# A decoder layer on eight cores: an earlier product on VectorE, full attention steps between masked ones, and a finer wait before the down projection

### What does this kernel compute?

```python
proj = xn @ w_in                                    # 2720 columns
# retention, in chunks of 128 tokens
scores = einsum('bnchd,bnmhd->bnhcm', qc, kc) * D
inner  = einsum('bnhcm,bnmhe->bnche', scores, vc)
cross  = einsum('bnchd,nbhde->bnche', qc, R_prev) * xi
ret_out = silu(rg) * head_groupnorm(inner + cross, ret_gn_w)
# MLA, causal: 8 heads, 96 features in q and k, 64 in v
s = einsum('bhqd,bhkd->bhqk', qi, kt) * scale
s = where(kpos <= qpos, s, -1e30)
mla_out = einsum('bhqk,bhkd->bhqd', softmax(s), vt)
mix = concatenate([ret_out, mla_out]) @ w_o
h  = x + rmsnorm(mix)
ff = (silu(hn @ w_gate) * (hn @ w_up)) @ w_down      # D_FF = 2816 = 22 * 128
h  = h + rmsnorm(ff)
out = h + rmsnorm(p @ w_ple_proj) * sigmoid(h @ w_ple_gate + b)
```

### Which lines change?

1. In stage 1 VectorE computes `probabilities` (scores times the causal mask) of the group before ahead of its `key_rope`, and so ahead of the rotary products of position 3; before, both came ahead of it.
2. In a run of the attention each of the six masked steps is followed by one full step, as long as there are full steps. The runs of query group 0 have none and stay as they were. The units stay at their step numbers.
3. TensorE no longer waits for all 22 activations of a quarter before the down projection. Its first matmul waits for 20 of them, and the matmuls of pieces 20 and 21 for the last two.

```diff
@@ dve_stage1, group c
             values(c, 0)
             if c >= 1:
                 latent_norm(c - 1)
+                probabilities(c - 1)
                 key_rope(c - 1)
             turn_products(c, 1)
-            if c >= 1:
-                probabilities(c - 1)
             values(c, 1)
@@ dve_stage1, after the last group
         latent_norm(NCH - 1)
+        probabilities(NCH - 1)
         key_rope(NCH - 1)
-        probabilities(NCH - 1)
@@ the list of attention steps
                 b0 = 16 * g
-                steps += [(p_, g, a, (b0, b0 + 1), 512), (p_, g, a, (b0 + 2, b0 + 3), 512),
-                          (p_, g, a, (b0 + 4, b0 + 5), 384), (p_, g, a, (b0 + 6, b0 + 7), 384),
-                          (p_, g, a, tuple(range(b0 + 8, b0 + 12)), 256), (p_, g, a, tuple(range(b0 + 12, b0 + 16)), 128)]
-                for k in range(4 * g - 1, -1, -1):
-                    steps += [(p_, g, a, (4 * k, 4 * k + 1), 512), (p_, g, a, (4 * k + 2, 4 * k + 3), 512)]
+                near = [(p_, g, a, (b0, b0 + 1), 512), (p_, g, a, (b0 + 2, b0 + 3), 512),
+                        (p_, g, a, (b0 + 4, b0 + 5), 384), (p_, g, a, (b0 + 6, b0 + 7), 384),
+                        (p_, g, a, tuple(range(b0 + 8, b0 + 12)), 256), (p_, g, a, tuple(range(b0 + 12, b0 + 16)), 128)]
+                far = [(p_, g, a, (4 * k + i, 4 * k + i + 1), 512) for k in range(4 * g - 1, -1, -1) for i in (0, 2)]
+                for i, s in enumerate(near):
+                    steps.append(s)
+                    steps += far[i:i + 1]
+                steps += far[len(near):]
@@ pe_stage3, quarter q
-            e.wait_ge(v_act, (q + 1) * NFC)
             for b in range(4):
...
                     for fc in range(NFC):
+                        if b == 0 and half == 0 and fc in (0, NFC - 2, NFC - 1):
+                            e.wait_ge(v_act, q * NFC + max(fc + 1, NFC - 2))
                         ins = e.matmul(banks[4 + 2 * (b % 2) + half], lhsT=ACTT[fc][:, own(b)], rhs=WD2[fc // 2][:, fc % 2, c], start=(fc == 0), stop=(fc == NFC - 1))
```

### Where does the old version spend its time?

One profiled execution on the slowest core, in us unless ns is written; L12 is line 12 of the kernel. 1 busy time (PEld: TensorE's weight loads), 2 busy tenths in 40 slices (PEclk: granted clock), 3 DMA queues, 4 the chain that ended last, 5 costly groups with the idle time before them and its releaser, 6 DMA issues.

```text
span 1778.7 us, 29776 instructions; the slowest of 8 cores (1772.1 to 1778.7 us)
## 1 busy us (share of the span) xinstructions
PE 1648.9 (93%) x9280; PEld 796.3 (45%) x9280; DVE 915.3 (51%) x1767; ACT 976.3 (55%) x1466; POOL 360.2 (20%) x457
## 2 busy tenths in 40 slices
PE   3899999999979999999999999979999999999998
PEld 1455555555544444445444433433444444444443
DVE  2677767777657647647556613883112121121276
ACT  4545454454468898898889899762121111121354
POOL 2445555555451000000000100001020010100222
PEclk9999999999989999999999999999999999999999
DMA  9744434434220000000000293468220020212654
GB/s 275 202 108 119 119 100 122 113 110 119 36 36 1 1 1 1 1 1 1 1 1 1 34 174 67 176 245 174 58 84 12 36 83 1 83 36 58 169 175 144
DMA packets 39798, 145.85 MB, mean 82 GB/s; under 512 B 4192, under 2 KB 4576, under 8 KB 36448
## 3 DMA queue, kind: packets, MB, share of 16 engines
q1 hardware_dynamic: 28800, 102.99, 16.8%
q0 software_dynamic: 10848, 40.97, 13.8%
HBM read 156.59 MB, written 28.31 MB: 104 GB/s over the span
## 4 chain that ended last, share of the span: by engine, by line
PE 70%; DVE 10%; ACT 8%; issue 6%; DMA 3%; POOL 2%; DVEq 0%; ACTq 0%; SPq 0%; POOLq 0%
PE ps L284 13%; PE ps L1047 10%; PE ps L1409 9%; PE ps L1385 9%; PE ps L1387 8%; PE ps L1034 6%; PE ps L1032 5%; ACT arena L1077 5%; PE ps L1422 3%; DMA arena<-w_in 2%; DVE arena L600 2%; PE ps L973 1%; PE ps L969 1%; DVE arena L571 1%; POOL arena L771 1%
## 5 line engine op out<-in xcount | busy, mean ns | idle before, releaser
L1077 ACT ACTIVATE arena<-ps 128x1024 bf16<-128x1024 f32 (+1 forms) x576 | 533.3, 974 | 70.9 <-PE ps L1032 38.8
L284 PE MATMUL ps<-arena 128*128 128x512 bf16 (+2 forms) x1920 | 387.1, 354 | 34.1 <-ACT arena L426 29.9
L1047 PE MATMUL ps<-arena 128*128 128x512 bf16 (+3 forms) x1280 | 332.8, 350 | 13.6 <-DVE arena L1162 13.4
L284 PEld LDWEIGHTS ps<-arena 128*128 128x128 bf16 x1920 | 181.7, 97 | 190.0 <-issue 44.0
L1471 ACT ACTIVATE arena<-ps 128x512 f32<-128x512 f32 x88 | 52.5, 597 | 243.8 <-PE ps L1387 243.8
L1555 DVE TENSOR_TENSOR arena<-arena,ps 128x512 bf16<-128x512 f32 x88 | 60.4, 688 | 239.2 <-ACT arena L1471 239.0
L1047 PEld LDWEIGHTS ps<-arena 128*128 128x128 bf16 x1280 | 117.0, 97 | 140.6 <-issue 33.8
L1032 PE MATMUL ps<-arena 96*128 96x512 bf16 (+3 forms) x640 | 167.5, 352 | 9.9 <-ACT arena L1077 4.5
L1385 PE MATMUL ps<-arena 128*128 128x512 bf16 x704 | 170.2, 384 | 3.9 <-DVE arena L1555 3.9
L1034 PE MATMUL ps<-arena 128*128 128x512 bf16 (+3 forms) x640 | 164.1, 346 | 7.1 <-ACT arena L1077 4.9
L1387 PE MATMUL ps<-arena 128*128 128x512 bf16 x704 | 168.3, 380 | 0.0
(11 more groups left out here) (201 smaller groups left out, 2131.4 us busy)
## 6 DMA issues: line engine op xcount, KB each, us to landing
arena<-x_all SPq DMA_DIRECT2D x80, 512.0 KB, 3.4
arena<-xt_all POOLq DMA_DIRECT2D x16, 1024.0 KB, 9.8
hs<-arena SPq DMA_DIRECT2D x32, 512.0 KB, 3.3
arena<-hs SPq DMA_DIRECT2D x32, 512.0 KB, 4.6
arena<-w_in SPq DMA_DIRECT2D x8, 1024.0 KB, 15.7
out<-arena SPq DMA_DIRECT2D x16, 512.0 KB, 3.0
arena<-w_gate POOLq DMA_DIRECT2D x8, 704.0 KB, 25.3
arena<-w_up POOLq DMA_DIRECT2D x8, 704.0 KB, 30.6
```

Of the source, the lines that this page charges most:

```text
L284: ins = e.matmul(pbank(c, pos)[:, 0:ncol], lhsT=XT[c % 2][:, kc, slot * 128:(slot + 1) * 128], rhs=w_in3[:, kc, c0:c0 + ncol], start=(kc = ...
L1047: ins = e.matmul(ACC[run(t) % 2][:, 512 - w:512], lhsT=VV[:, blk, 64 * a:64 * a + 128], rhs=pr[:, j, :], start=(first(t) and j == 0), stop ...
L1077: e.activation(out=prob_view(t), in_=score_view(t), func=AF.Exp).then_inc(a_ex, 1)
```

### What were the times without the change?

| | |
|---|---|
| median of 3 runs | 1780.6 us (lowest 1780.41) |
| the profiled execution, its own time | 1780.37 us |
| its span on the slowest core | 1778.7 us |
| spans of the eight cores | 1772.1 to 1778.7 us |
| TensorE busy (PE) | 1648.9 us, 93% of the span |
| VectorE busy (DVE) | 915.3 us, 51% |
| ScalarE busy (ACT) | 976.3 us, 55% |
| GpSimd busy (POOL) | 360.2 us, 20% |
| chain that ended last | PE 70%, DVE 10%, ACT 8%, issue 6%, DMA 3%, POOL 2% |

### What did the forecast say?

TensorE was taken to bound stages 1 and 3, ScalarE's exponentials the attention, with TensorE where units are mixed in. 1780.6 - 20 - 7 - 6 = 1747.6, so 1748 us; 8 in 10 between 1739 and 1760.

### What happened to the run time?

New time over old: 0.9867, so faster.

The changed kernel takes 1757.7 us (median of 4 runs, lowest 1756.5) against 1781.6 us before in the same comparison: 24.0 us less, a ratio of 0.9867 with a 95% interval of 0.985 to 0.9885. Each of these two medians takes in one execution in the chip's slower state (1934.4 us before, 1873.1 us after); the ratio is that of the fast executions, whose medians are 1780.6 and 1757.1 us, 23.5 us apart.

What follows compares the result with a forecast made beforehand.

Steps and rivals of the forecast that it cites:

- Stage 1, forecast -20 us: TensorE's 1.45 us wait for masked scores in 15 groups vanishes, 21.9 us; late bank frees cost 2 us; net minus 20.
- Stage 3, forecast -7 us: Before the down projection, four TensorE waits of 1.8 us are covered by 20 matmuls needing only earlier pieces: minus 7 us.
- The attention, forecast -6 us: Full steps between masks give VectorE time for copying finished sums: at most 10 us over 24 runs; net minus 6.
- ScalarE's 0.40 us of idle time: In the attention, ScalarE, which counts, idles only 0.40 us where VectorE copies finished sums between two masks.
- take some back: In the attention, the division's 0.95 us reciprocals now fall between masks, beside unit copies in places, reducing the gain.
- The way that was named for a slower kernel: In attention VectorE falls behind; 12 dividing runs lose 1 us at five step pairs, 60 us: about 1814; slower 0.02.

### Why the prediction held, and where its steps were off

The forecast was 1748 us, between 1739 and 1760, by three terms: 20 us less in stage 1, 7 less in stage 3 and 6 less in the attention. Measured were 1757.7 us, 24.0 us less than 1781.6 before. The main cause of the gain is the wait that vanished in stage 1: there VectorE's multiplication of the retention scores by the causal mask now comes ahead of the key rotation, and the attention starts 18.8 us earlier. The two terms of stages 1 and 3 came as forecast. The third did not, and it is nearly all of the miss of 10 us.

**Stage 1, forecast -20 us, measured -18.8.** The forecast said that TensorE's wait of 1.45 us per group, 21.9 us in all, would vanish, and that ScalarE's copy, now behind a later key rotation, would free a bank 0.1 to 0.2 us too late in each group. Both came so: after the change TensorE has no wait for these scores, and a new wait of 2.8 us in 15 places stands for the estimated 2 us. 21.9 less 2.8 is 19.1. With this part of the change alone, on cores 0 to 3, the attention starts at 500.4 in place of 519.6 us, and the span is 16.7 us shorter (1759.8 against 1776.5 us before on the same cores).

**Stage 3, forecast -7 us, measured -7.2.** The four waits of 1.8 us ahead of the down projection, 7.1 us, are gone, since 20 of its 22 matmuls of the first half can run before the last two activations are there. Two kernels that differ in this wait alone (both with the change of stage 1, neither with the new order) took 1776.0 and 1768.8 us, 7.1 us apart.

**The attention, forecast -6 us, measured +3.2.** This step failed. It took TensorE's 13.4 us of waits for masks as mostly waits at the start of a run, where VectorE copies the finished sums between two masks, and it expected that a full step between the masks would give those waits back. It was right that such a wait reaches the end, and wrong about what stood ahead of the masks. For each wait of TensorE for a mask, this is the operation of VectorE just ahead of that mask (us of waits in total, slowest core, read from the timelines):

| ahead of the mask | before | after |
|---|---|---|
| copies of finished sums | 1.8 | 0.6 |
| rotated queries of a later run (a unit) | 5.1 | 5.9 |
| other unit copies | 1.7 | 2.3 |
| divisions (reciprocals, product) | 4.8 | 11.8 |

- The waits that the new order was to remove were 1.8 us and not most of 13.4, and they fell by 1.2. One of the largest before (timeline, core 3) stands behind the rotated queries (L1102), and the sums (L1141) are copied after it:

```profile
744.00 0.68 DVE L1102 TENSOR_TENSOR arena<-arena 32x512 bf16<-32x512 f32 x1
744.71 0.70 DVE L1162 TENSOR_TENSOR arena<-arena 128x256 bf16<-128x256 bf16 x3
...
745.15 0.59 PE L1047 MATMUL ps<-arena 128*128 128x512 bf16 x2 [1.31 <-DVE arena L1162]
...
745.44 0.69 DVE L1141 COPY arena<-ps 64x512 f32<-64x512 f32 x1
```

- ScalarE's 0.40 us of idle time behind the last masked step of a run was not the price of a mask. Head pair 1, query group 3, head b has no wait of TensorE for a mask and takes 32.33 us; with all masks left out it takes 32.32 us, and the 0.40 us are still there. The exponential ahead of it has half the columns.
- The masks' price is found where TensorE waits for them. With all masks left out the attention took 589.7 us in the old order and 603.8 with them, a price of 14.1 us for 13.3 us of waits on core 1. The ten runs that have such waits lost 13.9 us of it, the other 22 runs 0.3. With the new order the price was 18.3 us (606.6 less 588.3).
- The divisions are what made the new order slower. It puts their five pieces (reciprocals of 0.95 us among them) between the masks, and TensorE's waits behind them grew by 7.0 us. The forecast named this ("take some back") and left some 4 us for it out of at most 10; it took the whole gain and 3 us more. Without masks the new order was 1.4 us shorter than the old one; with the divisions held back behind the masked steps it was 3.6 us shorter (594.4 against 598.0 us of attention). So the order itself gains, and its collision with the divisions is what loses: shown by these two pairs of kernels.
- The way that was named for a slower kernel, VectorE falling behind with divisions and copies of projections between the masks, is the mechanism that acted. Its size was far off: 60 us were named for 12 runs at 5 us each. Only 11 runs with full steps have divisions, since nothing is finished before the first, and the largest loss in one of them was 1.9 us (pair 3, group 3, head a, 35.0 to 36.9 us; against the old order with the other two parts of the change, 36.0 us, it is 0.9).

That the total came inside the range owes to the range being wide enough for a third term of the wrong sign, and not to that term.

What stays open: about 0.8 us that the run of pair 0, group 3, head b lost with the new order. It has no divisions, and the copies of the projections of later keys, values and queries, which VectorE makes between the steps, may be the cause. The same copies stand ahead of the masks in three head a runs of query group 2, which took 4.4 us less in total without masks; no kernel moved them. And on a chip whose cores 4 to 7 had a granted clock of 0.975, the slowest core showed only part of the gain of stage 1 (10.7 us by the medians, where cores 0 to 3 showed 16.7); why the clock of that die was lower was not looked into.

The Trainium skill, page "Perfetto Trace Analysis", section "Optimization Strategies", says to speed up those engines that block the critical path when the matmul engine stands idle. The traces agree: in stages 1 and 3, 29.0 us of TensorE's waits went and 2.8 us came, for 26.0 us of time, and in the attention 13.3 us of its waits for masks were worth 14.1 us when the masks were left out.

The Trainium skill, page "VectorE: DVE Perf Modes", section "Walkthrough: the 8-slice pipeline in each mode", says that a reciprocal runs as an iterative divide with a repeat count of 8. This case's trace agrees in kind: a reciprocal of 128 columns took 0.95 us and a copy of 512 columns 0.69, which is 7.4 against 1.3 ns a column with each instruction's fixed time in it; no run here tests the count of 8. That makes one reciprocal as long as three to four masks of 0.23 to 0.29 us, and it is why its place in VectorE's program matters.

### What carries over to other kernels?

A wait that stands once per group, always at the same place and with its engine otherwise busy, is worth nearly its full sum when the producer can be moved up: look at what the producer's engine does just before it, and at which bank or buffer those displaced operations free. Before crediting a sum of short waits to a change, look up for each of them which operation stood ahead of the awaited one, and count only those that the change moves away: here 1.8 of 13.4 us. Leaving the awaited operation out altogether tells run by run what the waits are worth. And when urgent short operations are spread over more steps, check what long work of the same engine was waiting for those steps: here the divisions came in between, and one condition that held them back was worth 12 us, half as much as the whole change.

### What did the runs show that I had not expected?

- The length of the attention hardly differs from one comparison and one core to another: 602.7 to 604.5 us on the 24 cores of three kernels with the old order. Within one of them the spans of the eight cores differ by 17.4 us (1748.8 to 1766.2, with granted clocks of 0.983 to 0.972), and the attention by 1.8. A stage's length, read from the trace, told differences of 3 us that the medians could not.
- VectorE's operations for the masks, 192 of 0.2 to 0.4 us (61.7 us of its time before the change), cost 14.1 us in the old and 18.3 us in the new order, close to TensorE's waits for them (13.4 and 20.6 us on the slowest cores).
- Holding back five short operations took 5.3 us out of one run of 30 steps (pair 3, group 3, head a, 36.9 to 31.6 us). They cost there by two ways, through the masks behind them and through unit copies behind them: with the masks left out, and the divisions where they were, this run still took 34.0 us in the old order, and TensorE waited 2.2 us in it for unit copies; with the masks in and the divisions held back it took 32.3 us.
